# Last pair of output weight tiles multiplied by token halves, the first half scaled and stored beside the second

## The chip, the core and the metric

The kernel runs on one NeuronCore of a Trainium2 chip. Its engines are TensorE (PE, matmuls into PSUM, with its weight loads shown as PEld), VectorE (DVE), ScalarE (ACT), GpSimd (POOL) and SyncE (SP), which here issues most of the transfers between HBM and SBUF. The engines run on their own and wait for each other by semaphores. The metric is the time of one execution on the device in microseconds; less is better.

## What is computed

One layer of a decoder over 256 prompt tokens and 64 sample tokens, which share all weights: RMSNorm, a wide input projection, three attention branches, a gated merge, an output projection with a residual add, and a final RMSNorm. The change is in the last two steps:

```
def rmsnorm(x, g):
    x32 = x.astype(jnp.float32)
    inv = lax.rsqrt(jnp.mean(x32 * x32, axis=-1, keepdims=True) + RMS_EPS)
    return (x32 * inv * g.astype(jnp.float32)).astype(x.dtype)
...
    return x + jnp.sum(gates * branches, axis=-2) @ w_out
...
y_prompt = rmsnorm(hp, final_norm_g)
y_sample = rmsnorm(hs, final_norm_g)
```

`D_MODEL` is 2048 and everything is float32. `merge` below is the sum over the gated branches.

## The kernel before

Activations lie transposed: 128 channels on the partitions, and for each of the KB = 16 channel blocks a row of TOK = 320 tokens. Weights come as a stream of 144 tiles of 128 x 2048 (1 MB each): tile pair j holds two tiles, u = 0 and u = 1, each all 16 input blocks of one output block. A tile goes through four hands, all with one buffer for each u:

- SP loads it to `raw[u]` (line 265).
- ACT rounds it to `w_hi[u]` (line 462, `split_hi`). It waits for the load and for `mm_done[u]`: PE must be through with the previous tile of this u, which used the same `w_hi[u]`.
- DVE writes the rest, `w_lo[u] = raw - w_hi` (line 667, `split_lo`), and gives `lo_ready[u]`.
- PE (`part`, lines 1091 to 1093) makes three matmuls for each input block: high weights by high input, high weights by low input, low weights by high input, all 320 tokens wide and into PSUM bank `W[u]`: 48 in all.

The two tiles of a pair alternate on PE; while it multiplies one, ACT and DVE split the other. The order on every engine is written out by hand, with hardware loops for the regular stretches.

The output projection is pairs J_OUT = 64 to J_END - 1 = 71, with the merged activations `mrg_hi` and `mrg_lo` as input. For each finished tile DVE adds half the bank to the residual, `y_t` (line 1043; line 1057 for the last pair), and POOL squares the block and adds it to `y_ss`, a sum over blocks for each partition and token (lines 443 and 445). Behind the last tile DVE squares the last block (`y_last`, 1060). PE sums both over the partitions with matmuls against ones, token on the partition (1396 and 1399), so that `st` holds three columns of 128 tokens. DVE, ACT (`Sqrt`, 657) and DVE again (reciprocal and one Newton step, 1066 to 1069) make the inverse root, DVE puts it on three diagonals (`y_diag`, 1071), and a matmul of each with ones (1403) spreads it over all partitions: bank S1 then holds the factor for each token. DVE then makes 16 blocks of `y_out` = `y_t` x gain x factor (1074), and SP stores them in eight transfers of two blocks (366), and waits for the last.

## Time and profile before

| | |
|---|---|
| median of 3 runs | 1137.45 us (1137.35 to 1137.53) |
| the profiled execution | 1136.5 us, its span 1134.7 us |
| PE busy | 1116.6 us (98%) |
| DVE, ACT, POOL busy | 598.0, 397.1, 63.8 us |
| DMA queue of SP | 185.64 MB, 47.9% of 16 engines |
| chain that ended last | PE 96%, DVE 2%, DMA 1% |

The span is from the first to the last recorded instruction of the profiled execution. A matmul's busy time (308 ns) is longer than the distance between two starts, since they are pipelined. A row of the timeline gives start, duration, engine, line, operation, tiles and shape, and in brackets how long the engine had been idle and who released it.

### The profile page before, as it was taken

Reading aid. Unit: us, or ns where it says so; the run is one execution under the profiler, and the core shown is the slowest. Engines: PE = TensorE matmul, PEld = TensorE weight load, DVE = VectorE, ACT = ScalarE, POOL = GpSimd, SP = SyncE. Lnnn points to the kernel's source line nnn. Section 1 sums busy time; section 2 is a strip of 40 time slices with the busy share of each in tenths; the row PEclk is TensorE's granted clock in tenths of the full one; section 3 lists DMA queues with packets and bytes.
Section 4 is the critical chain, followed back from the end, with each engine's and each line's share of the span. In section 5 each row is a group of like instructions: output and inputs, shape, how many; then the busy total and the mean of one; then the engine's idle time right before and its main releaser. Section 6 shows DMA issues by size and latency. Waiting matters only on the chain.

```text
span 1134.7 us, 19619 instructions
## 1 busy us (share of the span) xinstructions
PE 1116.6 (98%) x8126; PEld 1087.0 (96%) x8126; DVE 598.0 (53%) x888; ACT 397.1 (35%) x544; POOL 63.8 (6%) x112
## 2 busy tenths in 40 slices
PE   8999999999999999999999999999999999999995
PEld 6999999998999999999999999999999999999995
DVE  5974443422436767765555558454454454454444
ACT  6733222211334445443333334333333333332221
POOL 0014000000000000000000000000000000002221
PEclk9999999999999999999999999999999999999998
DMA  7546676533554333258888734444454544464432
GB/s 264 211 167 200 211 266 197 188 113 125 181 178 155 111 112 112 75 168 283 278 273 288 255 138 168 167 168 167 168 169 168 170 149 148 153 246 143 152 137 92
DMA packets 64201, 201.77 MB, mean 178 GB/s; under 512 B 6416, under 2 KB 36688, under 8 KB 45824
## 3 DMA queue, kind: packets, MB, share of 16 engines
q1 hardware_dynamic: 58848, 185.64, 47.9%
q0 software_dynamic: 2400, 10.89, 2.8%
q10 hardware_dynamic: 2880, 4.20, 1.1%
q8 instruction: 54, 0.88, 0.3%
q14 instruction: 19, 0.16, 0.0%
HBM read 193.48 MB, written 11.41 MB: 181 GB/s over the span
## 4 chain that ended last, share of the span: by engine, by line
PE 96%; DVE 2%; DMA 1%; SPq 0%; issue 0%; ACT 0%; ACTq 0%; DVEq 0%
PE bank L1091 28%; PE bank L1093 28%; PE bank L1092 28%; PE bank L1180 3%; DMA raw<-in_stream 1%; PE bank L1299 1%; DVE y_out L1074 1%; DVE h_lo L694 0%; PE bank L1236 0%; PE bank L1292 0%; PE bank L1314 0%; PE bank L1281 0%; PE bank L1214 0%; PE bank L1285 0%; PE bank L1321 0%; PE bank L1261 0%
## 5 line engine op out<-in xcount | busy, mean ns | idle before, releaser
L1091 PE MATMUL bank<-h_hi,w_hi 128*128 128x320 f32 x1552 | 485.5, 313 | 0.1
L1093 PE MATMUL bank<-h_hi,w_lo 128*128 128x320 f32 x1552 | 479.6, 309 | 0.0
L1092 PE MATMUL bank<-h_lo,w_hi 128*128 128x320 f32 x1552 | 479.5, 309 | 0.0
L462 ACT ACTIVATE w_hi<-raw 128x2048 fp32r<-128x2048 f32 x137 | 262.4, 1915 | 608.7 <-PE bank L1093 553.0
L667 DVE TENSOR_TENSOR w_lo<-raw,w_hi 128x2048 fp32r<-128x2048 f32 x137 | 318.8, 2327 | 166.2 <-ACT w_hi L462 166.2
L1091 PEld LDWEIGHTS bank<-h_hi,w_hi 128*128 128x128 f32 x1552 | 291.5, 188 | 4.5 <-issue 3.8
L1092 PEld LDWEIGHTS bank<-h_lo,w_hi 128*128 128x128 f32 x1552 | 291.5, 188 | 0.5
L1093 PEld LDWEIGHTS bank<-h_hi,w_lo 128*128 128x128 f32 x1552 | 291.3, 188 | 0.0
L1092 PE MATMUL bank<-oz_lo,w_hi 128*128 128x320 f32 x256 | 78.9, 308 | 0.0
L1093 PE MATMUL bank<-oz_hi,w_lo 128*128 128x320 f32 x256 | 78.8, 308 | 0.0
L1091 PE MATMUL bank<-mrg_hi,w_hi 128*128 128x320 f32 x256 | 78.8, 308 | 0.0
L1092 PE MATMUL bank<-mrg_lo,w_hi 128*128 128x320 f32 x256 | 78.8, 308 | 0.0
L1093 PE MATMUL bank<-mrg_hi,w_lo 128*128 128x320 f32 x256 | 78.8, 308 | 0.0
L1091 PE MATMUL bank<-oz_hi,w_hi 128*128 128x320 f32 x256 | 78.8, 308 | 0.0
L1018 DVE TENSOR_TENSOR g<-bank,inv 128x320 f32<-128x320 f32 x32 | 15.7, 491 | 71.9 <-PE bank L1093 71.9
L1092 PEld LDWEIGHTS bank<-oz_lo,w_hi 128*128 128x128 f32 x256 | 48.1, 188 | 0.0
L1093 PEld LDWEIGHTS bank<-oz_hi,w_lo 128*128 128x128 f32 x256 | 48.1, 188 | 0.0
L1091 PEld LDWEIGHTS bank<-oz_hi,w_hi 128*128 128x128 f32 x256 | 48.1, 188 | 0.0
L1091 PEld LDWEIGHTS bank<-mrg_hi,w_hi 128*128 128x128 f32 x256 | 48.0, 188 | 0.0
L1092 PEld LDWEIGHTS bank<-mrg_lo,w_hi 128*128 128x128 f32 x256 | 48.0, 188 | 0.0
L1093 PEld LDWEIGHTS bank<-mrg_hi,w_lo 128*128 128x128 f32 x256 | 48.0, 188 | 0.0
L807 DVE SCALAR_TENSOR_TENSOR q_t<-bank,inv 128x320 f32 (+1 forms) x15 | 7.4, 492 | 62.1 <-PE bank L1093 62.1
...
## 6 DMA issues: line engine op xcount, KB each, us to landing
...
```

The costliest lines, as they stand in the source:

```text
L462: nc.scalar.activation(w_hi[:, u], raw[:, u], ACT.Copy).then_inc(hi_ready[u], 1)
L667: nc.vector.tensor_tensor(w_lo[:, u], raw[:, u], w_hi[:, u].bitcast(f32), ALU.subtract).then_inc(lo_ready[u], 1)
L807: nc.vector.scalar_tensor_tensor(slot, W[u][:, 0:TOK], SCALE, inv[:], ALU.mult, ALU.mult).then_inc(w_free[u], 1)
L1018: nc.vector.tensor_tensor(g12[:, u, br, :], W[u][:, 0:TOK], inv[:], ALU.mult).then_inc(w_free[u], 1)
L1074: nc.vector.scalar_tensor_tensor(y_out[:, kb, :], y_t[:, kb, :], gains[:, 2, kb:kb + 1], S1[:, 0:TOK], ALU.mult, ALU.mult).then_inc(y_rdy, 1)
L1091: nc.tensor.matmul(out[:, 0:n], w_hi[:, u, kb, :], hi[:, kb, :], start=(kb == first), stop=False)
L1092: nc.tensor.matmul(out[:, 0:n], w_hi[:, u, kb, :], lo[:, kb, :], start=False, stop=False)
L1093: mm = nc.tensor.matmul(out[:, 0:n], w_lo[:, u, kb, :], hi[:, kb, :], start=False, stop=(kb == last))
L1180: mm = nc.tensor.matmul(out, raw[:, 1, s, :], blocks[:, c, s], start=(m + s == 0), stop=(m == 1 and s == CMP_STRIDE - 1), skip_group_check ...
L1299: mm = nc.tensor.transpose(bk[:, m * P:(m + 1) * P], p[:, m * P:(m + 1) * P], ident[:])
```

## The change

The last pair of weight tiles (j = 71) gets an order of its own on PE. First come the low weights of both tiles by the high input of all 320 tokens (16 matmuls for each tile, into the W banks). Then the high weights go over 160 tokens at a time, high and low input side by side in one matmul of 2 x 160 columns into one bank: tile 0 and tile 1 for the first 160 tokens, then both for the last 160. `mrg_hi` and `mrg_lo` become two halves of one tensor at the same addresses. DVE adds the three parts of each result to `y_t`.

For the first half the sum over partitions is one matmul against ones that already spreads it over all partitions, between the matmuls of the second half; the root and reciprocal then work on 128 x 160 values. For the second half it goes by two columns of `st` and diagonals as before. ACT multiplies each block of `y_t` by its gain when it is ready, and DVE only multiplies by the factor, several blocks in one instruction, in ten parts (`OUT_PARTS`: half, first block, end). Each part is stored by itself, and the output in HBM is laid out by halves and partitions, (2, 128, 16, 160) in place of (16, 128, 320). POOL no longer handles the second-last block.

```diff
+HALF = TOK // 2
+OUT_PARTS = ((0, 0, 2), (0, 2, 6), (0, 6, 8), (0, 8, 12), (0, 12, 16), (1, 0, 4), (1, 4, 8), (1, 8, 12), (1, 12, 14), (1, 14, 16))
...
+        mrg_both = at("mrg_both", [P, 2, KB, TOK], f32r, K_)
+        mrg_hi, mrg_lo = mrg_both[:, 0], mrg_both[:, 1]
...
-            for n in range(8):
-                sp.wait_ge(y_rdy, 2 * (n + 1))
-                sp.dma_start(A["y_out"][2 * n:2 * n + 2].rearrange("t p c -> p t c"),
-                             y_out[:, 2 * n:2 * n + 2, :]).then_inc(y_wr, 16)
+            for n, (h, k0, k1) in enumerate(OUT_PARTS):
+                sp.wait_ge(y_rdy, n + 1)
+                sp.dma_start(A["y_out"][h, :, k0:k1, :], y_out[:, k0:k1, h * HALF:(h + 1) * HALF]).then_inc(y_wr, 16)
...
+            def gained_block(kb):
+                act.wait_ge(w_free[kb % 2], kb // 2 + (J_OUT + 2))
+                nc.scalar.activation(y_out[:, kb, :], y_t[:, kb, :], ACT.Copy, scale=gains[:, 2, kb:kb + 1]).then_inc(y_gained, 1)
...
+            def gained_half(u, h):
+                c = slice(h * HALF, (h + 1) * HALF)
+                act.wait_ge(y_put, 2 * h + u + 3)
...
             for u in range(2):
-                dve.wait_ge(mm_done[u], J_END + 1)
...
+                dve.wait_ge(y_low, u + 1)
+                nc.vector.scalar_tensor_tensor(y_t[:, KB - 2 + u, :], W[u][:, 0:TOK], 0.5, y_t[:, KB - 2 + u, :], ALU.mult, ALU.add).then_inc(y_put, 1)
+
+            def half_block(u, h):
+                slot = y_t[:, KB - 2 + u, h * HALF:(h + 1) * HALF]
+                bk = ((P0, P1), (S2, OB))[h][u]
+                dve.wait_ge(y_half, 2 * h + u + 1)
+                dve.wait_ge(y_put, 2 * h + u + 2)
+                ch.link(nc.vector.scalar_tensor_tensor(slot, bk[:, 0:HALF], 0.5, slot, ALU.mult, ALU.add))
+                nc.vector.scalar_tensor_tensor(slot, bk[:, HALF:TOK], 0.5, slot, ALU.mult, ALU.add).then_inc(y_put, 1)
+                dve.wait_ge(y_put, 2 * h + u + 3)
+                return nc.vector.tensor_tensor(y_last[:, u, :], slot, slot, ALU.mult)
...
+            ch.link(half_block(0, 0))
+            ch.link(rest_added(0))
+            ch.link(half_block(1, 0))
+            nc.vector.tensor_tensor(y_sum[:, 0, :], y_sum[:, 0, :], y_last[:, 1, :], ALU.add).then_inc(y_squared, 1)
             dve.wait_ge(y_ssd, 1)
+            nc.vector.tensor_scalar(y_fac[:, 0, :], S0[:, 0:HALF], 1.0 / D_MODEL, EPS, ALU.mult, ALU.add).then_inc(y_v, 1)
             dve.wait_ge(y_r, 1)
+            newton(y_fac[:, 0, :], y_fac[:, 1, :], y_fac[:, 2, :])
+            ch.link(half_block(0, 1))
+            rest_added(1).then_inc(y_squared, 1)
+            scaled(0)
+            half_block(1, 1).then_inc(y_squared, 1)
+            scaled(1)
...
-            for kb in range(KB):
-                nc.vector.scalar_tensor_tensor(y_out[:, kb, :], y_t[:, kb, :], gains[:, 2, kb:kb + 1], S1[:, 0:TOK],
-                                               ALU.mult, ALU.mult).then_inc(y_rdy, 1)
...
-            with pe.Fori(1, KB // 2) as k:
+            with pe.Fori(1, KB // 2 - 1) as k:
...
+            def half_part(u, h, kbs):
+                out = ((P0, P1), (S2, OB))[h][u][:, 0:TOK].rearrange("p (n c) -> p n c", n=2)
+                for kb in kbs:
+                    mm = nc.tensor.matmul(out, w_hi[:, u, kb, :], mrg_both[:, :, kb, h * HALF:(h + 1) * HALF], start=(kb == 0), stop=(kb == KB - 1))
+                if kbs[-1] == KB - 1:
+                    mm.then_inc(y_half, 1)
+
+            for u in range(2):
+                pe.wait_ge(lo_ready[u], J_END + 1)
+                pe.wait_ge(w_free[u], J_END)
+                for kb in ALL:
+                    mm = nc.tensor.matmul(W[u][:, 0:TOK], w_lo[:, u, kb, :], mrg_hi[:, kb, :], start=(kb == 0), stop=(kb == KB - 1))
+                mm.then_inc(y_low, 1)
+            half_part(0, 0, ALL)
+            half_part(1, 0, ALL)
+            half_part(0, 1, range(0, 10))
+            pe.wait_ge(y_squared, 1)
+            nc.tensor.matmul(S0[:, 0:HALF], ones[:], y_sum[:, 0, :], start=True, stop=True).then_inc(y_ssd, 1)
+            half_part(0, 1, range(10, KB))
+            half_part(1, 1, ALL)
```

On PE, at the end of the program, this stands before the change. The rows of lines 1091 to 1093 are the end of the loop over the output pairs (bank is any PSUM bank):

```order
L1091 MATMUL bank<-mrg_hi,w_hi 128x320
L1092 MATMUL bank<-mrg_lo,w_hi 128x320
L1093 MATMUL bank<-mrg_hi,w_lo 128x320
L1390 REGISTER_ALU
L1390 COMPARE_AND_BRANCH
L1396 MATMUL bank<-ones,y_ss 128x1 x3
L1399 MATMUL bank<-ones,y_last 128x1 x3
L1403 MATMUL bank<-y_diag,ones 128x128 x2
L1403 MATMUL bank<-y_diag,ones 128x64
```

And this after it (line 1459 is the low pass of both tiles, 1451 the half passes, 1465 the sum over the first half):

```order
L1444 REGISTER_ALU
L1444 COMPARE_AND_BRANCH
L1459 MATMUL bank<-mrg_both,w_lo 128x320 x32
L1451 MATMUL bank<-mrg_both,w_hi 128x320 x42
L1465 MATMUL bank<-y_sum,ones 128x160
L1451 MATMUL bank<-mrg_both,w_hi 128x320 x22
L1472 MATMUL bank<-ones,y_sum 128x1 x2
L1475 MATMUL bank<-ones,y_last 128x1 x2
L1479 MATMUL bank<-y_diag,ones 128x128
L1479 MATMUL bank<-y_diag,ones 128x32
```

The last pair has left the loop: its 32 low matmuls come first, its 64 high ones behind them, and the sum for the first half stands between the 42nd and the 43rd of these.

On DVE, behind the loop over the output pairs, this stands before:

```order
L1057 SCALAR_TENSOR_TENSOR y_t<-bank,y_t 128x320 x2
L1060 TENSOR_TENSOR y_last<-y_t 128x320
L1064 TENSOR_SCALAR st<-bank 128x3
L1066 RECIPROCAL st<-st 128x3
L1067 SCALAR_TENSOR_TENSOR st<-st 128x3
L1068 TENSOR_TENSOR st<-st 128x3
L1069 SCALAR_TENSOR_TENSOR st<-st 128x3
L1071 TENSOR_SCALAR y_diag<-ident,st 128x128 x3
L1074 SCALAR_TENSOR_TENSOR y_out<-y_t,gains,bank 128x320 x16
```

After the change, the same engine from the last square on (line 1103 is a part of the output scaled; with `y_fac` it belongs to the first half, with bank to the second):

```order
L1086 TENSOR_TENSOR y_last<-y_t 128x160
L1103 TENSOR_TENSOR y_out<-y_out,y_fac 128x4x160
L1119 TENSOR_SCALAR st<-bank 128x2
L1103 TENSOR_TENSOR y_out<-y_out,y_fac 128x2x160
L1093 RECIPROCAL st<-st 128x2
L1094 SCALAR_TENSOR_TENSOR st<-st 128x2
L1095 TENSOR_TENSOR st<-st 128x2
L1096 SCALAR_TENSOR_TENSOR st<-st 128x2
L1124 TENSOR_SCALAR y_diag<-ident,st 128x128 x2
L1103 TENSOR_TENSOR y_out<-y_out,y_fac 128x4x160 x2
L1103 TENSOR_TENSOR y_out<-y_out,bank 128x4x160 x3
L1103 TENSOR_TENSOR y_out<-y_out,bank 128x2x160 x2
```

The sixteen scaled blocks have become ten parts, and three of the five of the first half stand ahead of the second half's root.

On ACT, the end of the program is this after the change (line 461 rounds the last weight tile, 654 and 659 multiply blocks and half blocks by the gain, 672 and 676 are the roots); before, a table load and one root on `st` followed the loop of line 462:

```order
L461 ACTIVATE w_hi<-raw 128x2048
L654 ACTIVATE y_out<-y_t,gains 128x320 x3
L659 ACTIVATE y_out<-y_t,gains 128x160 x2
L672 ACT_TABLE_LOAD
L672 ACTIVATE y_fac<-y_fac 128x160
L659 ACTIVATE y_out<-y_t,gains 128x160 x2
L676 ACTIVATE st<-st 128x2
```

The table load stands behind two half blocks which wait for DVE's adds.

## Rows read from the trace of the kernel before

**Rows 1.** The page: busy time of each engine; the chain that ended last.

```profile
PE 1116.6 (98%) x8126; PEld 1087.0 (96%) x8126; DVE 598.0 (53%) x888; ACT 397.1 (35%) x544; POOL 63.8 (6%) x112
...
PE 96%; DVE 2%; DMA 1%; SPq 0%; issue 0%; ACT 0%; ACTq 0%; DVEq 0%
```

**Rows 2.** Windows: length, busy us of PE, PEld, DVE, ACT, POOL, clock, DMA share, GB/s.

```profile
1112.70:1119.90 7.20, 7.20 (x52) 7.20 (x51) 0.49 (x1) 0.00 (x0) 1.59 (x2) 1.00 0.00 0
...
1127.00:1130.00 3.00, 0.00 (x0) 0.00 (x0) 3.00 (x8) 0.00 (x0) 0.00 (x0) 0.50 1.00 350
1130.00:1132.00 2.00, 0.00 (x0) 0.00 (x0) 1.86 (x5) 0.00 (x0) 0.00 (x0) 0.50 0.98 355
```

**Rows 3.** Timeline of DVE, then of ACT, over the last pair (start, us, ...).

```profile
1105.95 0.49 DVE L1043 SCALAR_TENSOR_TENSOR y_t<-bank,y_t 128x320 f32 x1 [2.46 <-PE bank L1093]
1107.83 2.62 DVE L667 TENSOR_TENSOR w_lo<-raw,w_hi 128x2048 fp32r<-128x2048 f32 x1 [1.40 <-ACT w_hi L462]
1112.87 0.49 DVE L1057 SCALAR_TENSOR_TENSOR y_t<-bank,y_t 128x320 f32<-128x320 f32 x1 [2.41 <-PE bank L1093]
...
1105.89 1.91 ACT L462 ACTIVATE w_hi<-raw 128x2048 fp32r<-128x2048 f32 x1 [5.18 <-PE bank L1093]
1107.82 1.28 ACT L657 ACT_TABLE_LOAD   x1
```

**Rows 4.** Chain in order of time (one row), then the timeline of DVE behind it.

```profile
1119.72 0.16 PE bank L1093
...
1119.91 0.49 DVE L1057 SCALAR_TENSOR_TENSOR y_t<-bank,y_t 128x320 f32<-128x320 f32 x1 [6.55 <-PE bank L1093]
1120.43 0.49 DVE L1060 TENSOR_TENSOR y_last<-y_t 128x320 f32<-128x320 f32 x1
...
1122.28 0.18 DVE L1066 RECIPROCAL st<-st 128x3 f32<-128x3 f32 x1 [0.27 <-ACT st L657]
...
1124.43 7.42 DVE L1074 SCALAR_TENSOR_TENSOR y_out<-y_t,gains,bank 128x320 f32<-128x320 f32 x16 [0.67 <-PE bank L1403]
```

**Rows 5.** Tile y_out: its stores, ns, first and last start; time to landing.

```profile
L366 SPq DMA_DIRECT2D out_y_out<-y_out x8: 372/372/400, 1125.5 to 1131.9; - x8
...
DMA to landing us min/median/max: 2.4/2.4/2.4
```

**Rows 6.** Line 1141 (sums over 256 columns), then PE's timeline at the end.

```profile
L1141 PE MATMUL bank<-m_ss,ones x2: 377/377/377, 73.1 to 73.3; 128*128 128x256 f32 x2
...
1123.42 0.97 PE L1403 MATMUL bank<-y_diag,ones 128*128 128x128 f32 x6 [1.61 <-DVE y_diag L1071]
```

**Rows 7.** Windows around the fall of the clock (columns as in rows 2).

```profile
1122.90:1123.90 1.00, 0.48 (x4) 0.48 (x5) 0.82 (x4) 0.00 (x0) 0.00 (x0) 1.00 0.00 0
...
1123.90:1124.10 0.20, 0.20 (x5) 0.20 (x3) 0.00 (x0) 0.00 (x0) 0.00 (x0) 0.94 0.00 0
...
1124.10:1124.40 0.30, 0.29 (x3) 0.11 (x1) 0.00 (x0) 0.00 (x0) 0.00 (x0) 0.50 0.00 0
```

**Rows 8.** Groups by form: DVE, then ACT (busy us, mean ns); one row of DVE's timeline.

```profile
L685 DVE RECIPROCAL inv<-inv 128x320 f32<-128x320 f32 x1 | 2.1, 2145 | 0.0
...
L685 DVE RECIPROCAL inv_m<-inv_m 128x256 f32<-128x256 f32 x1 | 1.8, 1753 | 0.5 <-ACT inv_m L511 0.5
...
L786 DVE TENSOR_TENSOR v_tmp<-bank,inv_m 128x256 f32<-128x256 f32 x4 | 1.7, 424 | 6.4 <-PE bank L1093 6.4
...
L504 ACT ACTIVATE inv<-rt 128x320 f32<-128x320 f32 x1 | 0.5, 474 | 0.0
L511 ACT ACTIVATE inv_m<-rt 128x256 f32<-128x256 f32 x1 | 0.4, 418 | 3.1 <-DVE rt L678 3.1
...
54.54 1.68 DVE L699 TENSOR_TENSOR kv_t<-bank,inv 128x320 f32<-128x320 f32 x4
```

**Rows 9.** Windows in the sample stage, with loads of small and of large runs.

```profile
495.50:498.00 2.50, 2.50 (x20) 2.50 (x19) 1.83 (x6) 0.48 (x1) 0.00 (x0) 1.00 1.01 262
...
524.00:526.00 2.00, 2.00 (x34) 1.81 (x36) 0.48 (x1) 0.42 (x1) 0.00 (x0) 1.00 1.07 391
```

More of the change, by code:

```diff
@@ L205, in build @@
         y_ss = fixed("y_ss", [P, TOK])
-        y_last = fixed("y_last", [P, TOK])
-        y_diag = fixed("y_diag", [P, 3, P])
+        y_last = fixed("y_last", [P, 2, HALF])
+        y_sum = fixed("y_sum", [P, 2, HALF])
+        y_fac = fixed("y_fac", [P, 3, HALF])
+        y_diag = fixed("y_diag", [P, 2, P])
         bank = [ctx.enter_context(nc.psum_tensor(f"bank{n}", [P, 512], f32)) for n in range(8)]
@@ new lines, in rest_added, with newton @@
+            def rest_added(h):
+                dve.wait_ge(y_sums, 2 * KB - 3)
+                return nc.vector.tensor_tensor(y_sum[:, h, :], y_ss[:, h * HALF:(h + 1) * HALF], y_last[:, 0, :], ALU.add)
+            def newton(v, y, t):
+                ch.link(nc.vector.reciprocal(y, y))
+                ch.link(nc.vector.scalar_tensor_tensor(t, y, -0.5, y, ALU.mult, ALU.mult))
+                ch.link(nc.vector.tensor_tensor(t, t, v, ALU.mult))
+                ch.link(nc.vector.scalar_tensor_tensor(y, t, 1.5, y, ALU.add, ALU.mult))
@@ new lines, in scaled @@
+            def scaled(n):
+                h, k0, k1 = OUT_PARTS[n]
+                out = y_out[:, k0:k1, h * HALF:(h + 1) * HALF]
+                dve.wait_ge(y_gained, KB if h == 0 else KB + 2)
+                fac = (y_fac[:, 1, :], S1[:, 0:HALF])[h]
+                nc.vector.tensor_tensor(out, out, fac.unsqueeze(1).to_broadcast([P, k1 - k0, HALF]), ALU.mult).then_inc(y_rdy, 1)
+            ch.link(half_block(0, 0))
+            ch.link(rest_added(0))
+            ch.link(half_block(1, 0))
@@ L1063, in _ @@
+            nc.vector.tensor_tensor(y_sum[:, 0, :], y_sum[:, 0, :], y_last[:, 1, :], ALU.add).then_inc(y_squared, 1)
             dve.wait_ge(y_ssd, 1)
-            nc.vector.tensor_scalar(v, S0[:, 0:3], 1.0 / D_MODEL, EPS, ALU.mult, ALU.add).then_inc(y_v, 1)
+            nc.vector.tensor_scalar(y_fac[:, 0, :], S0[:, 0:HALF], 1.0 / D_MODEL, EPS, ALU.mult, ALU.add).then_inc(y_v, 1)
             dve.wait_ge(y_r, 1)
-            ch.link(nc.vector.reciprocal(y, y))
-            ch.link(nc.vector.scalar_tensor_tensor(t, y, -0.5, y, ALU.mult, ALU.mult))
@@ L1068, in _ @@
-            ch.link(nc.vector.tensor_tensor(t, t, v, ALU.mult))
-            ch.link(nc.vector.scalar_tensor_tensor(y, t, 1.5, y, ALU.add, ALU.mult))
-            for n in range(3):
+            newton(y_fac[:, 0, :], y_fac[:, 1, :], y_fac[:, 2, :])
[4 more added lines that the diff above has]
+            scaled(1)
+            dve.wait_ge(y_ssd, 2)
+            nc.vector.tensor_scalar(st[:, 0:2], S0[:, 256:258], 1.0 / D_MODEL, EPS, ALU.mult, ALU.add).then_inc(y_v, 1)
@@ L1071, in _ @@
+            scaled(2)
+            dve.wait_ge(y_r, 2)
+            newton(st[:, 0:2], st[:, 3:5], st[:, 6:8])
+            for n in range(2):
                 nc.vector.tensor_scalar_mul(y_diag[:, n, :], ident[:], st[:, 3 + n:4 + n]).then_inc(y_turned, 1)
+            scaled(3)
+            scaled(4)
             dve.wait_ge(y_inv, 1)
-            for kb in range(KB):
-                nc.vector.scalar_tensor_tensor(y_out[:, kb, :], y_t[:, kb, :], gains[:, 2, kb:kb + 1], S1[:, 0:TOK],
-                                               ALU.mult, ALU.mult).then_inc(y_rdy, 1)
+            for n in range(5, len(OUT_PARTS)):
+                scaled(n)
@@ L1395, in _ @@
+            half_part(0, 1, range(10, KB))
+            half_part(1, 1, ALL)
+            firsts = (0, HALF - P)
+            pe.wait_ge(y_v, 1)
+            pe.wait_ge(y_squared, 2)
             for n, first in enumerate(firsts):
-                nc.tensor.matmul(S0[:, n:n + 1], y_ss[:, first:first + P], ones[:, 0:1], start=(n == 0), stop=False, skip_group_check=True)
-            pe.wait_ge(y_squared, 1)
+                nc.tensor.matmul(S0[:, 256 + n:257 + n], y_sum[:, 1, first:first + P], ones[:, 0:1], start=(n == 0), stop=False, skip_group_check=True)
@@ L1398, in _ @@
+            pe.wait_ge(y_squared, 3)
             for n, first in enumerate(firsts):
-                mm = nc.tensor.matmul(S0[:, n:n + 1], y_last[:, first:first + P], ones[:, 0:1], start=False, stop=True, skip_group_check=True)
+                mm = nc.tensor.matmul(S0[:, 256 + n:257 + n], y_last[:, 1, first:first + P], ones[:, 0:1], start=False, stop=True, skip_group_check=True)
             mm.then_inc(y_ssd, 1)
-            for n, (c0, c1) in enumerate(((0, P), (P, SEQ), (SEQ, TOK))):
+            for n, (c0, c1) in enumerate(((0, P), (P, HALF))):
```

41 lines of the change are left out of this document (20 added, 21 removed).

## The prediction

> **What bounds the kernel now.** I read the page's shares first [rows 1]: PE is busy 98% of the span and nearly the whole chain of waits is matmuls, so before the last matmul only TensorE's time counts. Next, the output projection by engine: with PE never idle in it [rows 2], the timeline of the others [rows 3] shows its rhythm. PE starts a matmul every 0.147 us (DVE takes up tiles of 48 matmuls at 1112.87 and 1119.91, 7.04 us apart). ACT splits a weight tile as soon as PE has left it, DVE makes the low part from that, and PE needs both 7 us later. Last, the chain behind the last matmul [rows 4]: that matmul starts at 1119.72 (first row), DVE takes its result up at 1119.91; from there the path is squares, sums, root, turning the factors (4.5 us), sixteen scaled blocks (7.42 us, to 1131.85), and the last store, issued at 1131.9 and landed 2.4 us later [rows 5]. The change works on these 14.8 us and on the 14 us of matmuls before them.
>
> **1. The last pair on PE.** Count and width stay: 96 matmuls of 320 columns, 32 on the low weights and 64 on the high ones (160 tokens high beside 160 low). One is added, ones times the summed squares, 160 columns. The nearest rows are two records of 377 ns for 256 columns, starting at 73.1 and 73.3, and six records for 320 columns in 0.97 us [rows 6]: between 0.25 and 0.49 us of PE; I take 0.35.
>
> The order changes more than the count. Before, tile 0 keeps PE busy 7.04 us while tile 1 is split. Now PE needs tile 1's low part after 16 matmuls. The last pair starts at 1119.72 - 95 x 0.147 = 1105.79, so the low pass of tile 0 ends at 1108.14. Tile 1's high part cannot start before PE has left its buffer; ACT makes it from 1105.89 to 1107.80 and DVE the low part from 1107.83 to 1110.45 [rows 3], and nothing in the change moves either. So PE **stands still from 1108.14 to about 1110.50, 2.36 us**. Nothing is behind it on PE that could fill in. The end of the dense matmuls comes at 1110.50 + 80 x 0.147 + 0.35 = 1122.6 instead of 1119.87: **+2.7 us**.
>
> Does the clock survive this? In the trace the granted clock is 1.00, the 2.4 GHz level, up to 1123.9, 4 us after the last dense matmul, with PE idle for 1.61 us of it [rows 6] and only small matmuls besides, and falls to 0.50 by 1124.1 [rows 7]. A hole of 2.4 us is shorter than that, so I keep 2.4 GHz; rival B prices the other case. The Trainium skill ("TensorE: Matmul & The Clock Gate", "What's actually happening") says that the throttled clock is the default and that activity releases it, which speaks against any added hole; this trace agrees that the fall comes some time after the work thins out.
>
> **2. DVE until the first factors.** Prices for 160 elements. STT or TT: 492 ns at 320 and 424 at 256 [rows 4, 8] is 1.06 ns an element, so 0.325 us, 0.355 us with the handover by semaphore (1119.91 + 0.49 to 1120.43). Reciprocal: 2145 at 320 and 1753 at 256 gives 1.165 us. ACT's root: 474 and 418 give 0.334.
> First half: PE ends its tiles at 1115.2 and 1117.54 and does ten more matmuls to 1119.0. DVE: two adds, square, sum, 1117.58 to 1118.97. So the sums matmul finds its operand at about the moment PE arrives, 1119.03: no second stall, at most 0.1 us. Its result is there at 1119.5 and DVE's step ends at 1119.85. ACT has put gained copies (an ACT pass over 320 columns is 0.474 us [rows 8], half of them about 0.4) before the table load, and the last of them waits for DVE's add at 1118.3; load 1.28 us [rows 3], so the root can begin at 1120.0, ends 1120.37. Reciprocal and three steps: 1122.6.
>
> **3. DVE from there is never idle**, because PE's second-half tiles are ready at 1120.3 and 1122.6. Two adds, a square, a sum (tile 0): 1124.0; first part of two blocks issued within 0.40; two adds, a square (tile 1): 1125.4; part of four blocks; st; part of two blocks; the small Newton steps (0.18 us each, as in [rows 4]), two diagonals: 1127.8. Parts are priced by issue distance: TT from PSUM does four of 320 in 1.68 us, 0.40 apart [rows 8], hence 0.06 + 1.06 ns an element: 0.40 for two half blocks and 0.74 for four. Before, the scaling cost 0.46 a block, since it also multiplied by the gain; ACT now does this, 14 whole and 4 half blocks, in idle time (5 us a tile [rows 3], some 0.5 us needed), and this is the change's true gain: 16 x 0.464 = 7.42 becomes 6 x 0.74 + 4 x 0.40 = 6.0 us (+1.4 in our favour). Parts 3 and 4 run 1127.76 to 1129.23 and cover the turning of the second factors (two matmuls, 0.65 us, done by 1128.5). The five parts of the second half take 3.0 us: **DVE ends at 1132.3, 0.45 us later than before.** POOL loses its last square and addition, which lay under the matmuls and were worth nothing; DVE gets them, by halves, in the steps above. In sum: 2.7 later at PE's end; the serial part behind PE's end is 9.7 in place of 12.0, since the first half's rooting and one part of the scaling have moved before it, though paid for by the reciprocal of 160 elements (1.17 us in place of 0.18) and by the second half's own adds.
>
> **4. Stores.** Ten transfers in place of eight, same 2.62 MB; SP needs 0.37 us to issue one [rows 5], less than DVE to make one. Before, the 16 engines are at share 1.00 and 350 and 355 GB/s from 1127 to 1132 [rows 2]: the queue is full at the very rate at which DVE produces (327,680 B in 0.93 us, 352 GB/s). Now DVE hands over parts 3 to 9, 24 half blocks of 81,920 B = 1.97 MB, from 1128.6 to 1132.3, faster (up to 327,680 B in 0.74 us, 443 GB/s) than that. Parts 0 to 2 are gone by then. So **the stores become the last bound**. Before, from first issue at 1125.5 [rows 5] to span end at 1134.7: 2.62 MB at 354 GB/s is 7.4 us of data, and 1.8 us lie around it. After: 1128.6 + 1.8 + 1.97 MB / rate. The rate is not shown for this shape: in SBUF a run is now 640 B in place of 1280. Bounds from rows: 391 GB/s at best (a stretch with large loads) and 262 at share 1.01 (loads of 512 to 4096 B a run) [rows 9]; that is a span end of 1135.4 to 1137.9. If transfers did not bind at all, the last, half as large, would follow DVE: 1132.35 + 2.4 + 0.4 = 1135.1. The same stores with longer runs give 354 (1136.0) and are the nearest row; with some loss for shorter runs I take 330 GB/s, **1136.4**.
> The Trainium skill ("DMA: Bandwidth & Descriptors", "Why small descriptors are slow (HBM only)") gives each packet about 3 extra cycles on 32-byte beats. By it 640 B in place of 1280 B would be 23/20 against 43/40 beats, 7% slower: 330 GB/s, and the same sum. No run here shows this.
>
> **Sum**: span end 1136.4 against 1134.7, +1.7, with the bounds +0.4 (stores that don't bind) to +3.2 (262 GB/s). The profiled execution was 1136.5 us, 1.8 around its span; the median of the runs shown is 1137.45, 0.95 above it, and differences are added to the median: 1137.45 + 1.7, **1139.1 us**.
>
> **Rivals.**
> A. *The stores' rate decides and is poor*: under about 300 GB/s because 640 B runs double the pieces per byte. For it: 262 GB/s at full share [rows 9]; against: that stretch mixes three shapes and directions differ. At 262 the sum is +3.2: 1140.7. It decides from 300 GB/s down (1128.6 + 1.8 + 6.6 = 1137.0, +2.3).
> B. *The clock falls in the hole of 2.36 us.* One mechanism: PE's standstill thins the activity, the granted clock goes to the 1.2 GHz level and the passes behind the hole take double. Price: at least the 16 matmuls of the second low pass, 16 x 0.147 = +2.35 (the dense work behind the hole is 80 matmuls, so at most +11.7). For it: the fall at 1124.1 with PE records still busy half the time; against: 4 us before it came. 1139.1 + 2.35 = 1141.4. With A it is the other side: slower by more than can be missed.
> C. *PE has no hole*, because tile 1's low part is early enough or the passes do not wait. For it: nothing in the rows but that ACT and DVE have 5 and 2.5 us of slack a tile; against: they wait for PE's own release of the buffer. Price -2.36: 1136.7, and with stores that don't bind 1135.5.
> D. *The end follows DVE*: the stores keep up, +0.4: 1137.9, the lower part of the forecast's own range.
>
> **How the numbers follow.** This kernel's runs lie within 0.02%, but I count 0.2%, 2.3 us, as the least that tells a change: faster is under 1135.2, slower is over 1139.7. Forecast with D (1137.4 to 1139.7): 0.62. A: 0.17. B: 0.09. C: 0.12, of which 0.05 with something more that my prices overrate, under 1135.2. So same is 0.62 + 0.07 = 0.69, slower 0.26, faster 0.05. Range: from just under C's 1136.7 to 1141.0, which takes in A and stops short of B.
>
> **What would show it.** Right: a PE hole of about 2.4 us right behind the first 16 matmuls on low weights, with the DVE low part as releaser; dense matmuls ending 2.7 us later; a reciprocal of 1.17 us; DVE without idle time from 1120.4 on and ending near 1132.3; DMA share at 1.00 until some 1.8 us behind the last part, at 300 to 355 GB/s; the clock at 1.00 over the half passes. Wrong: no hole (C), a clock of 0.50 in the passes (B), matmuls on two runs of 160 columns spaced other than 0.147 us (each 0.01 us more is 0.64 us), or DVE idle between the halves.

## Result and profile after

| | before | changed |
|---|---|---|
| median, first set (6 runs each) | 1137.32 us (1136.13 to 1137.53) | 1141.45 us (1139.27 to 1142.80) |
| median, second set (the rerun below) | 1137.36 us (29 runs) | 1141.60 us (1139.34 to 1142.64, 7 runs) |
| ratio, first set | | 1.0035, 95% interval [1.0025, 1.0044] |
| profiled execution, span | 1136.5, 1134.7 us | 1140.8, 1139.0 us |

The changed kernel is slower by 4.1 us, 0.35%. The forecast was 1139.1 and its range ended at 1141.0. Its six runs lie over 3.5 us; those of the kernel before lie over 1.4 us in this set and over 2.2 in the second, so both kernels spread more than the 0.02% that the prediction took from three runs.

In the profiled execution the output stage as a whole begins 1.06 us later than in that of before: DVE makes the last low part at 1108.89, against 1107.83 in [rows 3]. This is no effect of the new stage: a rounding of ACT that starts at 537.06 us before starts at 538.11 after, and in the profiled executions of all the kernels below the last low part starts anywhere from 1107.30 to 1109.03. To compare stage with stage, 1.06 us is taken off each time of after. The page's shares of the chain that ended last, which answer to the second of [rows 1], say almost nothing of the change:

```profile
PE 95%; DVE 2%; DMA 1%; ACT 1%; SPq 0%; issue 0%; DVEq 0%; ACTq 0%
```

The stage's own rows say more. First the timeline of PE (start us, us, engine, line, operation, tiles, count, and in brackets the idle time before it and its releaser):

```profile
1106.69 2.51 PE L1459 MATMUL bank<-mrg_both,w_lo 128*128 128x320 f32 x16
1111.57 2.61 PE L1459 MATMUL bank<-mrg_both,w_lo 128*128 128x320 f32 x16 [2.37 <-DVE w_lo L686]
1114.02 6.32 PE L1451 MATMUL bank<-mrg_both,w_hi 128*128 128x320 f32 x42
1120.43 0.54 PE L1465 MATMUL bank<-y_sum,ones 128*128 128x160 f32 x2
1120.70 3.50 PE L1451 MATMUL bank<-mrg_both,w_hi 128*128 128x320 f32 x22
1125.61 0.58 PE L1472 MATMUL bank<-ones,y_sum 128*128 128x1 f32 x4 [1.42 <-DVE y_sum L1090]
1126.87 1.01 PE L1475 MATMUL bank<-ones,y_last 128*128 128x1 f32 x4 [0.69 <-DVE y_last L1086]
```

The hole stands in the second row: 2.37 us, released by DVE's low part, as worked out. The 42 half-pass matmuls of the third row take no longer than before, as the line's own view shows (duration of one in ns, first and last start in us):

```profile
L1451 PE MATMUL bank<-mrg_both,w_hi x42: 305/311/311, 1114.0 to 1120.0; 128*128 128x320 f32 x42
```

That is 41 steps in 6.01 us (1114.02 + 6.32 - 0.31 is the last start), 0.147 us each. The time goes at the sums matmul instead: 0.67 us pass from the 42nd start (1120.03) to the 43rd (1120.70), and the 22 matmuls behind need 3.19 us for 21 steps, 0.1 more than 0.147 us each. Next the timelines of DVE and ACT, which answer to [rows 3 and 4]:

```profile
1108.89 2.62 DVE L686 TENSOR_TENSOR w_lo<-raw,w_hi 128x2048 fp32r<-128x2048 f32 x1 [1.40 <-ACT w_hi L461]
1121.01 0.32 DVE L1110 TENSOR_SCALAR y_fac<-bank 128x160 f32<-128x160 f32 x1 [0.63 <-PE bank L1465]
1121.80 1.15 DVE L1093 RECIPROCAL y_fac<-y_fac 128x160 f32<-128x160 f32 x1 [0.47 <-ACT y_fac L672]
1124.07 0.33 DVE L1083 SCALAR_TENSOR_TENSOR y_t<-bank,y_t 128x160 f32<-128x160 f32 x1
1127.92 0.16 DVE L1119 TENSOR_SCALAR st<-bank 128x2 f32<-128x2 f32 x1 [0.37 <-PE bank L1475]
1129.58 1.55 DVE L1103 TENSOR_TENSOR y_out<-y_out,y_fac 128x640 f32<-128x640 f32 x2
1131.05 3.07 DVE L1103 TENSOR_TENSOR y_out<-y_out,bank 128x640 f32<-128x640 f32 x5
...
1120.13 1.28 ACT L672 ACT_TABLE_LOAD   x1
```

DVE waits only 0.37 us between the two roots and ends at 1134.12. The store engines are done 4 us later and the span ends 4.9 us later, as the tile's view (the row that answers to [rows 5]) and the windows show (length, busy us of PE, PEld, DVE, ACT, POOL, clock, DMA share, GB/s):

```profile
L370 SPq DMA_DIRECT2D out_y_out<-y_out x10: 372/386/1165, 1125.9 to 1135.2; - x10
...
DMA to landing us min/median/max: 1.9/2.9/4.1
```

```profile
1129.00:1130.00 1.00, 0.48 (x2) 0.48 (x3) 0.96 (x4) 0.00 (x0) 0.00 (x0) 0.50 1.06 330
...
1132.00:1133.00 1.00, 0.00 (x0) 0.00 (x0) 1.00 (x2) 0.00 (x0) 0.00 (x0) 0.50 1.10 341
1133.00:1134.00 1.00, 0.00 (x0) 0.00 (x0) 1.00 (x3) 0.00 (x0) 0.00 (x0) 0.50 1.03 304
1134.00:1135.00 1.00, 0.00 (x0) 0.00 (x0) 0.12 (x1) 0.00 (x0) 0.00 (x0) 0.50 0.99 266
...
1137.00:1138.00 1.00, 0.00 (x0) 0.00 (x0) 0.00 (x0) 0.00 (x0) 0.00 (x0) 0.50 0.99 268
```

Here is a riddle: the same instruction form with the same 640-byte runs moves 330 to 341 GB/s for the first half of the tokens and 266 to 275 for the second. The queue even holds SP back: one issue takes 1165 ns, and the last comes at 1135.2, 1.1 us behind DVE's end.

### The profile page after: what moved, and what is told of

The parts are those of the page before. It is cut to its first block, busy times and chain, and to the rows that moved or that the text cites. A ratio compares the mean times of both kernels' runs of the same rounds, so it can differ in the third digit from the quotient of the medians.

```text
span 1139.0 us, 19625 instructions
## 1 busy us (share of the span) xinstructions
PE 1118.0 (98%) x8122; PEld 1087.9 (96%) x8122; DVE 602.5 (53%) x900; ACT 405.5 (36%) x563; POOL 62.5 (5%) x110
## 4 chain that ended last, share of the span: by engine, by line
PE 95%; DVE 2%; DMA 1%; ACT 1%; SPq 0%; issue 0%; DVEq 0%; ACTq 0%
PE bank L1145 28%; PE bank L1146 27%; PE bank L1147 27%; PE bank L1234 3%; DMA raw<-in_stream 1%; PE bank L1353 1%; DVE h_lo L713 0%; PE bank L1290 0%; PE bank L1346 0%; PE bank L1451 0%; DVE y_out L1103 0%; PE bank L1368 0%; PE bank L1335 0%; PE bank L1268 0%; PE bank L1339 0%; PE bank L1375 0%
## 5 line engine op out<-in xcount | busy, mean ns | idle before, releaser
L1145 PE MATMUL bank<-mrg_both,w_hi 128*128 128x320 f32 x224 | 69.0, 308 | 0.0
L1146 PE MATMUL bank<-mrg_both,w_hi 128*128 128x320 f32 x224 | 69.0, 308 | 0.0
L1147 PE MATMUL bank<-mrg_both,w_lo 128*128 128x320 f32 x224 | 69.0, 308 | 0.0
L1145 PEld LDWEIGHTS bank<-mrg_both,w_hi 128*128 128x128 f32 x224 | 42.1, 188 | 0.0
L1146 PEld LDWEIGHTS bank<-mrg_both,w_hi 128*128 128x128 f32 x224 | 42.1, 188 | 0.0
L1147 PEld LDWEIGHTS bank<-mrg_both,w_lo 128*128 128x128 f32 x224 | 42.1, 188 | 0.0
```

The costliest lines, as they stand in the source:

```text
L1145: nc.tensor.matmul(out[:, 0:n], w_hi[:, u, kb, :], hi[:, kb, :], start=(kb == first), stop=False)
L1146: nc.tensor.matmul(out[:, 0:n], w_hi[:, u, kb, :], lo[:, kb, :], start=False, stop=False)
L1147: mm = nc.tensor.matmul(out[:, 0:n], w_lo[:, u, kb, :], hi[:, kb, :], start=False, stop=(kb == last))
```

## Experiments

Three questions: what does the hole cost, does the clock suffer in it, and what slows the second half's stores? RUNS, HOLE and ROOT are names for three edits, shown at e1_runs, e3_hole and e4_all. Except where it is said otherwise each run is the changed kernel with one edit.

### e1_runs: long runs on both sides of a store

```
-        y_out = fixed("y_out", [P, KB, TOK])
+        y_out = fixed("y_out", [P, 2, KB, HALF])
...
-                sp.dma_start(A["y_out"][h, :, k0:k1, :], y_out[:, k0:k1, h * HALF:(h + 1) * HALF]).then_inc(y_wr, 16)
+                sp.dma_start(A["y_out"][h, :, k0:k1, :].rearrange("p k c -> p (k c)"), y_out[:, h, k0:k1, :].rearrange("p k c -> p (k c)")).then_inc(y_wr, 16)
...
```

The lines of ACT and DVE that write y_out follow the new order of its axes.

> The changed kernel, but y_out lies in SBUF by halves, so that each stored part is one run of 1280 or 2560 B a partition on both sides; the layout in HBM is the changed one. The changed kernel took 4.0 us more than the one before, and its last stores ran at 266 to 275 GB/s at share 1.00 for 4 us behind DVE's end. Theory (the 640 B runs in SBUF set the rate): the rate goes back to 350 GB/s or more, the 1.97 MB of parts 3 to 9 need 5.6 us in place of 7.3, and the time falls by 1.3 to 1.9 us, to about +2.4 over the kernel before. Rival (the new layout in HBM, a pitch of 10,240 B from one partition to the next, slows the writes): the rate stays near 270 and the time stays at +4.0.

Measured: 1139.52 us (1137.41 to 1140.52), ratio 1.0017 [1.0008, 1.0026]: 2 us below the changed kernel. The windows of its profile show stores at 384 to 399 GB/s, and something else, the clock (the column ahead of the DMA share):

```profile
1112.00:1113.00 1.00, 1.00 (x8) 1.00 (x7) 0.00 (x0) 0.00 (x0) 0.00 (x0) 0.82 0.00 0
1113.00:1114.00 1.00, 1.00 (x5) 1.00 (x5) 0.00 (x0) 0.00 (x0) 0.00 (x0) 0.50 0.00 0
...
1133.00:1134.00 1.00, 0.00 (x0) 0.00 (x0) 1.00 (x3) 0.00 (x0) 0.00 (x0) 0.50 0.99 384
1134.00:1135.00 1.00, 0.00 (x0) 0.00 (x0) 0.79 (x2) 0.00 (x0) 0.00 (x0) 0.50 1.02 399
```

The stores' shape is worth about 2 us, so they did bound the end: in this profile 3.2 us pass from DVE's end (1134.79) to the end of the span, in place of 4.9. In this execution TensorE was at 0.50, the 1.2 GHz level, behind the hole, which the profiled execution of the changed kernel does not show.

### e2_hbm_old: only the layout in HBM as before

```
-                sp.dma_start(A["y_out"][h, :, k0:k1, :], y_out[:, k0:k1, h * HALF:(h + 1) * HALF]).then_inc(y_wr, 16)
+                sp.dma_start(A["y_out"][k0:k1, :, h * HALF:(h + 1) * HALF].rearrange("t p c -> p t c"), y_out[:, k0:k1, h * HALF:(h + 1) * HALF]).then_inc(y_wr, 16)
...
-    out_shapes = {"y_out": (2, P, KB, HALF), "kv_out": (20, P, TOK), "mem_out": (8, P, N_MEM), "win_old": (DEC_BATCH, PAST, 4 * HD)}
+    out_shapes = {"y_out": (KB, P, TOK), "kv_out": (20, P, TOK), "mem_out": (8, P, N_MEM), "win_old": (DEC_BATCH, PAST, 4 * HD)}
```

> The changed kernel, but y_out in HBM has the layout of the kernel before (16 blocks, 128 channels, 320 tokens); SBUF as in the changed one, so runs are 640 B on both sides. Theory of the run length: rate near 270 GB/s and +4.0 us as in the changed kernel. Rival (the layout in HBM): back to 350 GB/s and about +2.4 us.

Measured: 1141.08 us (1139.86 to 1141.88), ratio 1.0036 [1.0022, 1.0050]; stores at 268 to 271 GB/s at the end, landing 1.9/2.9/4.1 us. The same as the changed kernel: where the pieces lie in HBM does not matter, which leaves the SBUF side or the place in time.

### e3_hole: another order of the passes

```
                 mm.then_inc(y_low, 1)
-            half_part(0, 0, ALL)
-            half_part(1, 0, ALL)
+                half_part(u, 0, ALL)
```

> The changed kernel with one reordering on PE: low pass of tile 0, its first half pass, low pass of tile 1, its first half pass. Theory (the hole of 2.4 us behind the first low pass is on the path): PE has work until tile 1's low part is there, the hole shrinks to 0.2 us, and everything behind it comes 2.3 us earlier: +1.7 over the kernel before. Rival 1 (DVE's own work or the stores bound the end, and the hole costs less): under 1 us gained. Rival 2 (the clock): the granted clock shows 1.00 there in the changed kernel, so nothing more than 2.4 is to be had.

Measured: 1137.98 us (1137.10 to 1138.99), ratio 1.0005 [0.9996, 1.0014]. The high pass of tile 0 fills the hole, since it doesn't need tile 1. That brings 3.5 us, more than the hole's 2.37. In the profiles, neither of which has the fall of the clock, the way from the last low part to DVE's end is 2.5 us shorter (22.69 us against 25.23). The last stores still move at 269 to 270 GB/s.

### e4_all: RUNS, HOLE and the root ahead of the half gains on ACT

ROOT is this edit:

```
-            gained_half(0, 0)
-            gained_half(1, 0)
             act.wait_ge(y_v, 1)
             nc.scalar.activation(y_fac[:, 1, :], y_fac[:, 0, :], ACT.Sqrt).then_inc(y_r, 1)
+            gained_half(0, 0)
+            gained_half(1, 0)
             gained_half(0, 1)
```

> Long runs (as e1), the reordering (as e3), and ACT's first root ahead of the gained half blocks, so that the table load is done early (worth 0.1 us by the trace: the load ended at 1121.42, DVE's operand was there at 1121.33). Theory: the parts add, 4.0 - 1.6 - 2.3 - 0.1 = 0.0 us against the kernel before. Rival: the stores are still last, at DVE's faster pace, and give back some of it: +0.5 to +1.0.

Measured: 1136.11 us (1135.10 to 1136.66), ratio 0.9989 [0.9980, 0.9998]: the one kernel of this study whose interval lies below the kernel before, by 1.4 us. ROOT gives little: DVE's wait for the root is 0.40 us in place of 0.47.

### e5_before_short and e6_before_long: the kernel before with other runs

Both keep the kernel before and change only how y_out is laid out and stored: e5 keeps rows of 160 tokens 768 bytes apart in SBUF (runs of 640 B), e6 stores runs of 2560 B. In both y_out lies by partition in HBM, (128, 16, 320).

```
e5: -        y_out = fixed("y_out", [P, KB, TOK])
    +        y_out = fixed("y_out", [P, 2 * KB, 192])
    ...
    +                sp.dma_start(A["y_out"][:, 2 * n:2 * n + 2, :].rearrange("p t (h c) -> p (t h) c", h=2),
    +                             y_out[:, 4 * n:4 * n + 4, 0:TOK // 2]).then_inc(y_wr, 16)
    ...
e6: +                sp.dma_start(A["y_out"][:, 2 * n:2 * n + 2, :].rearrange("p t c -> p (t c)"),
    +                             y_out[:, 2 * n:2 * n + 2, :].rearrange("p t c -> p (t c)")).then_inc(y_wr, 16)
    ...
```

> The kernel before, with y_out in SBUF in rows of 160 tokens, 768 B apart, and in HBM by partition (128, 16, 320), so that its eight stores go in runs of 640 B; nothing else. Theory (run length in SBUF sets the rate, near 270 GB/s, as it did in the changed kernel and with the old layout in HBM too): 2.62 MB at 270 in place of 354 GB/s is 9.7 in place of 7.4 us, +2.3 us. Rival (the rate belongs to the changed kernel's order of parts, not to the runs): 0.0.

> The kernel before, with y_out in HBM by partition (128, 16, 320), so that its eight stores go in runs of 2560 B; nothing else. Theory: the transfers could go at 385 to 399 GB/s, as with the long runs of the changed kernel, but DVE makes 352 GB/s, so the share falls under 1.00 and the time stays within 0.3 us. Rival (the engines were the bound at 354 GB/s): up to 0.7 us faster.

Measured: e5 1137.34 us, ratio 1.0002 [0.9993, 1.0011]; e6 1136.67 us, ratio 0.9993 [0.9984, 1.0002]. The window of e5 that answers to the second of [rows 2], then that of e6:

```profile
1127.00:1130.00 3.00, 0.00 (x0) 0.00 (x0) 3.00 (x8) 0.00 (x0) 0.00 (x0) 0.50 1.11 342
```

```profile
1127.00:1130.00 3.00, 0.00 (x0) 0.00 (x0) 3.00 (x7) 0.00 (x0) 0.00 (x0) 0.50 0.94 360
```

Runs of 640 B move at 342 GB/s when laid out like this. So the theory that short runs as such bring the rate down to 270, rival A's reason and my first reading of e1, fell. They do cost a little: the engines are at 1.11 for 342 GB/s where those of before are at 1.00 for 350, and in the profile the span ends 3.36 us behind DVE's end in place of 2.85.

The profile of e5 shows one thing more. Its program is the kernel before up to the scaling, yet the clock falls earlier in it:

```profile
1121.00:1122.00 1.00, 0.28 (x3) 0.19 (x2) 0.38 (x3) 0.21 (x1) 0.00 (x0) 0.67 0.00 0
1122.00:1123.00 1.00, 0.10 (x1) 0.11 (x1) 0.90 (x6) 0.00 (x0) 0.00 (x0) 0.50 0.00 0
```

The last dense matmul starts at 1119.03 here and the clock falls at 1121.34 (0.67 over the window is 0.66 us at 0.50), 2.3 us later. In the profile of before the same step took over 4 us (1119.72 to between 1123.9 and 1124.1, [rows 4 and 7]). So this lag is no fixed time, even for the same work.

### e7_fill: dummy work in the hole

```
             for u in range(2):
+                if u:
+                    for n in range(15):
+                        nc.tensor.matmul(P1[:, 0:TOK], w_hi[:, 0, n, :], mrg_hi[:, n, :], start=True, stop=True)
                 pe.wait_ge(lo_ready[u], J_END + 1)
```

> The changed kernel with 15 matmuls more in the hole on PE, into a bank that the first half pass of tile 1 then starts anew; they end before tile 1's low part is there, so the hole is filled and nothing comes earlier. Closing the hole by order gave 3.5 us, where the hole is 2.35. Theory: in part of the executions the clock falls to 0.50 for 3.5 us behind the hole (it did in the profile of the long-run kernel, from 1112.7 to 1116.2, not in that of the changed kernel); each fall costs 1.7 us, and with the hole filled it never falls: 1.0 to 1.2 us faster than the changed kernel in the median, and its runs spread over 2 us in place of 3.5. Rival (the excess came from DVE's order behind the hole): as the changed kernel, +4.0.

Measured: 1140.06 us (1139.01 to 1140.70), ratio 1.0022 [1.0013, 1.0031]. PE's timeline:

```profile
1109.05 2.36 PE L1458 MATMUL bank<-mrg_both,w_hi 128*128 128x320 f32 x15
1111.59 2.62 PE L1462 MATMUL bank<-mrg_both,w_lo 128*128 128x320 f32 x16 [0.18 <-DVE w_lo L686]
```

The second low pass starts no earlier than in the changed kernel (1111.59 against 1111.57), the stores are as slow (264 to 275 GB/s), and yet the median is 1.4 us lower and the runs spread over 1.7 us, not 3.5. All that changed is that PE is busy where it stood still. Its clock is at 1.00 through all the passes.

### e8_again: the changed kernel once more

> The changed kernel itself once more, beside the others. Expected +4.0 us over the kernel before, runs spread over 3 us in two groups 1.7 us apart, and in the profile either a clock of 1.00 behind the hole or 0.50 for 3.5 us.

Measured: 1141.60 us (1139.34 to 1142.64), ratio 1.0032 [1.0021, 1.0044]. This time the profiled execution (span 1140.3) has the fall. PE's timeline, then its windows:

```profile
1111.71 3.80 PE L1459 MATMUL bank<-mrg_both,w_lo 128*128 128x320 f32 x16 [2.38 <-DVE w_lo L686]
1115.31 6.71 PE L1451 MATMUL bank<-mrg_both,w_hi 128*128 128x320 f32 x42
1122.10 0.54 PE L1465 MATMUL bank<-y_sum,ones 128*128 128x160 f32 x2
```

```profile
1112.00:1113.00 1.00, 1.00 (x8) 1.00 (x8) 0.06 (x1) 0.00 (x0) 0.00 (x0) 0.87 0.00 0
1113.00:1114.00 1.00, 1.00 (x6) 1.00 (x5) 0.00 (x0) 0.00 (x0) 0.00 (x0) 0.50 0.00 0
...
1115.00:1116.00 1.00, 1.00 (x5) 1.00 (x5) 0.45 (x1) 0.00 (x0) 0.00 (x0) 0.50 0.00 0
1116.00:1117.00 1.00, 1.00 (x8) 1.00 (x7) 0.04 (x1) 0.00 (x0) 0.00 (x0) 0.92 0.00 0
```

From the second low pass to the sums matmul 10.39 us pass (1111.71 to 1122.10), in the first profile 8.86 (1111.57 to 1120.43): the fall costs PE 1.5 us, and it comes in some executions of one kernel and not in others. At DVE's end 1.1 us of it are left (26.36 us behind the start of the last low part against 25.23): in this execution the clock is at 1.00 again for the last sums, and DVE does not have to wait the 0.37 us for them.

### e9_shift64 and e10_shift128: where the runs begin

y_out begins at byte 142,912 of a partition, 64 past a multiple of 256, and its rows are 1280 = 5 x 256 B long. So the first half's runs all begin 64 past a multiple and lie in three blocks of 256 B, the second half's 192 past one and lie in four. In e5 every run began at 64. A pad ahead of y_out moves that, and with it only the small buffers that lie behind y_out:

```
+        y_pad = fixed("y_pad", [P, 16])        # e10: [P, 32]
         y_out = fixed("y_out", [P, KB, TOK])
```

> The changed kernel with 64 bytes of nothing ahead of y_out in each SBUF partition; instructions, order and stores untouched. Now y_out begins 64 bytes past a multiple of 256: the 640-byte runs of the first half begin there too (each touches three blocks of 256 bytes), those of the second half 192 bytes past one (four blocks). With the pad they begin at 128 and at 0 past a multiple, three blocks each. Theory of the start address: the stores of both halves run at 330 to 345 GB/s, those of the second half too (268 in the changed kernel), the last store lands 1.2 to 1.6 us sooner, about 1140.0 us against a kernel before of 1137.4. Rival (what the second half's stores suffer is their place in time, a full queue or the end of the program, not their address): 265 to 275 GB/s in the last 4 us, 1141.4.

> The changed kernel with 128 bytes of nothing ahead of y_out: now the first half's runs begin 192 bytes past a multiple of 256 (four blocks) and the second half's 64 past one (three). Theory of the start address: the two rates change places: about 270 GB/s while the first half is stored, 330 to 345 for the second; since only the second half's stores end the kernel, about 1140.0 us, as with the pad of 64. Rival (place in time): first half 330 to 340, second 265 to 275, 1141.4, as unpadded.

Measured: e9 1139.43 us (1138.58 to 1140.96), ratio 1.0022 [1.0013, 1.0031]; e10 1140.88 us (1139.72 to 1141.81), ratio 1.0031 [1.0019, 1.0043]. Windows of e9, both from second-half stores:

```profile
1134.00:1135.00 1.00, 0.00 (x0) 0.00 (x0) 0.00 (x0) 0.00 (x0) 0.00 (x0) 0.50 1.12 349
1135.00:1136.00 1.00, 0.00 (x0) 0.00 (x0) 0.00 (x0) 0.00 (x0) 0.00 (x0) 0.50 1.13 351
```

and of e10, first half, then second:

```profile
1130.00:1131.00 1.00, 0.62 (x3) 0.62 (x4) 0.96 (x4) 0.00 (x0) 0.00 (x0) 0.50 1.01 273
...
1133.00:1134.00 1.00, 0.00 (x0) 0.00 (x0) 1.00 (x2) 0.00 (x0) 0.00 (x0) 0.50 0.98 266
...
1136.00:1137.00 1.00, 0.00 (x0) 0.00 (x0) 0.00 (x0) 0.00 (x0) 0.00 (x0) 0.50 1.13 356
1137.00:1138.00 1.00, 0.00 (x0) 0.00 (x0) 0.00 (x0) 0.00 (x0) 0.00 (x0) 0.50 1.12 351
```

The two rates change places with the address, and only with it: that settles it. In e1 and e4_all every stored run begins at 64, since each part starts at an even block of 640 B and 1280 is 5 x 256; so e1's 2 us were the address and the length of the runs together. The time of e10 was expected at about 1140.0 and is 0.9 above. Its stores still had a backlog of slow first-half ones when the second half's began (266 GB/s at 1133), and it spent 4.5 us from DVE's end (1134.98) to the end of the span, against 4.9 in the changed kernel and 4.0 in e9. That its profile has the fall of the clock too (0.50 from 1112 to 1115) shows only that the fall is frequent.

### e11_hole_shift: HOLE and the pad of 64 bytes

> Matmuls in the order low 0, first half 0, low 1, first half 1 (no hole on TensorE) and the pad of 64 bytes ahead of y_out. If the gain of the order (3.5 us measured by itself) and that of the pad (1.2 to 1.6 us) are separate: 1136.5 us, 0.9 below the kernel before. If the stores end the kernel only where the DVE is late (rival), the two share one gain: 1137.7 to 1138.

Measured: 1136.71 us (1136.37 to 1137.39), ratio 0.9993 [0.9984, 1.0003]. PE's timeline, and a window of its last stores:

```profile
1108.46 2.51 PE L1452 MATMUL bank<-mrg_both,w_hi 128*128 128x320 f32 x16
1111.00 2.62 PE L1460 MATMUL bank<-mrg_both,w_lo 128*128 128x320 f32 x16
```

```profile
1132.00:1133.00 1.00, 0.00 (x0) 0.00 (x0) 0.00 (x0) 0.00 (x0) 0.00 (x0) 0.50 1.12 347
```

The gains add up: 1.27 us below e3_hole, 2.7 below e9, 4.7 to 4.9 below the changed kernel, and its runs spread over 1.0 us. Two edits, one of them 64 bytes of nothing, take back all of the loss; whether the kernel is faster than before stays open, since the interval takes in 1.

### e12_simple: no halves

This is the kernel before, with the gains of blocks 0 to 13 on ACT, the scaling of DVE in parts of several blocks and longer runs in the stores:

```
+PARTS = ((0, 2), (2, 6), (6, 10), (10, 14), (14, 15), (15, 16))
...
+            dve.wait_ge(y_gained, KB - 2)
+            for k0, k1 in PARTS[:4]:
+                out = y_out[:, k0:k1, :]
+                nc.vector.tensor_tensor(out, out, S1[:, 0:TOK].unsqueeze(1).to_broadcast([P, k1 - k0, TOK]), ALU.mult).then_inc(y_rdy, 1)
...
```

> The kernel before, whole tokens, no halves and no side-by-side matmuls. ScalarE applies the gains to blocks 0 to 13 while it has time (as in the changed kernel), the DVE then multiplies by the factors in parts of 2, 4, 4 and 4 blocks (about 0.87 + 3 x 1.6 = 5.7 us) and two blocks the old way (0.9 us): 6.6 us instead of 7.4. Stores in six parts of long runs (1280 bytes a block, blocks side by side in HBM, the rates of 338 to 366 GB/s measured so). If the scaling on the DVE ends the kernel before (my reading): 0.8 to 1.0 us sooner, 1136.4 us. If the stores end it (rival, 5.24 MB / 350 GB/s from the first scaled block on is 15.0 us, however fast the DVE is ... here 2.62 MB, 7.5 us): no gain, 1137.2, with DMA still at work over 2.5 us behind the DVE's last block. The kernel shows what the halves are worth: less than e4_all's 1136.1 says they gained something.

Measured: 1136.60 us (1135.82 to 1138.42), ratio 0.9996 [0.9987, 1.0005]. DVE ends at 1131.18 and stores run at 404 to 420 GB/s until 1133, so it is the stores that end it: the gains bring DVE's end 1.6 us forward against e6_before_long (22.44 us behind the start of the last low part against 24.06), and the span's end comes 3.8 us behind it in place of 2.7. Its time is that of e6 (1136.67), where DVE does all the scaling: what the gains on ACT bring by themselves can't be told from nothing. Against e11 (1136.71) the halves bring nothing either; e4_all is 0.5 us better than both.

## Why the prediction was wrong

The direction, the hole and most of DVE's work were right. Two steps were not: the clock, which the sum left at 2.4 GHz behind the hole, and the rate of the last stores, which it took too high. The profiles show where each of them stands, if every execution is measured from the start of DVE's last low part (us; the last column is the median of all its runs):

| | clock falls behind the hole | low part to DVE's end | DVE's end to end of span | sum | median |
|---|---|---|---|---|---|
| before | no hole | 24.02 | 2.85 | 26.87 | 1137.3 to 1137.5 |
| forecast | no | 24.5 | 4.1 | 28.6 | 1139.1 |
| changed | no | 25.23 | 4.88 | 30.1 | 1141.45 |
| changed, e8_again | yes | 26.36 | 4.87 | 31.2 | 1141.60 |
| e7_fill | hole filled | 25.09 | 4.88 | 30.0 | 1140.06 |
| e9_shift64 | no | 24.84 | 4.04 | 28.9 | 1139.43 |
| e3_hole | no hole | 22.69 | 4.89 | 27.6 | 1137.98 |
| e11_hole_shift | no hole | 22.48 | 4.04 | 26.5 | 1136.71 |
| e4_all | no hole | 22.43 | 3.14 | 25.6 | 1136.11 |

**Step 1, hole: right.** 2.37 us, forecast 2.36. Without it DVE's end comes 2.36 us earlier (e9 to e11) or 2.54 (changed to e3), all with the clock kept.

**Step 1, spacing and the sums matmul.** The prediction had named another spacing of the half-pass matmuls as a way to be wrong; it is 0.147 us as forecast. The one added matmul was under-priced: 0.35 us were taken for it, and the two steps around it take 0.67 and about 0.25 us where two of 0.147 would be 0.29, so it costs 0.63. The low pass of tile 1 takes 0.1 us more (2.45 us from start to start, the same in e7 and e11, unexplained).

**Step 1, clock: failed.** This step takes the time past the range. It was "A hole of 2.4 us is shorter than that, so I keep 2.4 GHz". It read [rows 7] as what TensorE forgives, but they show how late the fall came after the work had thinned in one execution; in e5 it came after 2.3 us. Behind the hole it comes late as well: PE stopped at 1109.33 in e8 and the clock fell at 1112.74 (0.87 over the window is 0.26 us at 0.50), when PE had been busy again for a microsecond; in e10 it stopped at 1108.90 and fell at 1111.74. Of six profiled executions with the hole, three kept the clock (the changed kernel's first, e2, e9) and three lost it (e1, e8, e10), the first and e8 with one and the same program. Without the fall the time would have stayed inside the range: e7_fill, with PE kept busy and stores as slow as those of the changed kernel, has 1140.06 and no run above 1140.7, while 10 of the changed kernel's 13 timed executions lie above 1141.0.

How often it falls is less sure than that it does. The mean granted clock of a run can't tell, since it counts the low clock at the end of the program too: e5 has no hole and 0.994, e8's profile has the fall and 0.994, and the fastest run of e8 (1139.34) has 0.993. The times of e9 do fall into two groups (1138.6 to 1139.4 and 1139.9 to 1141.0), 1.65 us between their centres, which fits the fall but is no proof of it.

Rival B was this, at chance 0.09 and 2.35 us. The price was too high, since the low clock lasts 3.4 us (e8: 1112.74 to 1116.16) and costs PE 1.5 of them; the chance was far too low. The rule that I had cited beside it, that the throttled clock is the default and activity releases it (the Trainium skill, "TensorE: Matmul & The Clock Gate", "What's actually happening"), did speak against the change. These traces agree with it in that the clock went down behind a standstill of 2.4 us in three of six.

**Step 2: right but for the sums matmul.** Table load 1.28, root, and a reciprocal of 1.15 (forecast 1.17), which starts at 1121.80 - 1.06 = 1120.74, 0.37 later than forecast. A gained block on ACT takes about 0.5 us (three in 1.45), hidden as assumed.

**Step 3: right in kind.** DVE's last five parts take 3.07 (forecast 3.0). It ends at 1134.12 - 1.06 = 1133.06, forecast 1132.3: about 0.4 of the 0.8 is the later sums matmul and low pass, and 0.4 the last sums, 1.01 us at the 1.2 GHz level in place of 0.61 (e8, at 2.4 GHz), for which DVE waits 0.37.

**Step 4: "the stores become the last bound" right, the rate mis-sized.** 330 GB/s was taken; the first half had 330 to 341, the second 266 to 275. From DVE's end to the end of the span it was 4.9 us, and 4.0 with the pad: 0.85 us in the profiles, 1.27 by times (e3 less e11). Rival A had the number nearly right (262) for the wrong reason: it is not that runs are short, but that their start address puts each across one block of 256 B more. The Trainium skill has this ("DMA: Bandwidth & Descriptors", "How a descriptor splits into AXI transactions"): a transaction has to begin at a multiple of 256 B, and what lies between that and the run's start is fetched for nothing. By its count, which is an estimate here, the runs at 192 take 26 beats, those at 64, 128 and 0 take 22, 24 and 20. The measured rates agree only in part: 0, 64 and 128 all move at 330 to 356 GB/s and 192 at 266 to 275, so what they show is the number of blocks (three or four), not of beats.

**Rivals C and D** were wrong: the hole is there, and the stores don't keep up.

**Balance.** The table gives +3.2 us over the kernel before where the clock stays and +4.4 where it falls; the medians of both sets say +4.1 and +4.2. Where the clock stays, e9 is +2.0 by the table, 0.3 above the forecast of +1.7, and that is luck in part: the sums matmul and the low pass cost 0.4 more than forecast and the rate of the padded stores, 341 to 351 GB/s, was better than the 330 taken. What gives e4_all its 0.5 us over e11 is in the stores: DVE ends equally early in both, and the span 0.9 us sooner behind it. e4's stores have longer runs; its other edit, ROOT, is worth 0.1 us at most (DVE waits 0.40 us in place of 0.47 and ends 0.05 sooner). **Open:** why the clock falls in one execution and not in another.
